# Where GpSimd takes four of the first modulation units, the filter's spectrum is made after the first down product, and block 1's mixer runs in new orders

**Trace summary.** One profiled execution on the slowest core, in us unless ns is written; L12 is line 12 of the kernel. 1 busy time (PEld: TensorE's weight loads), 2 busy tenths in 40 slices (PEclk: granted clock), 3 DMA queues, 4 the chain that ended last, 5 costly groups with the idle time before them and its releaser, 6 DMA issues.

```text
span 2565.6 us, 38654 instructions
## 1 busy us (share of the span) xinstructions
PE 2456.3 (96%) x14366; PEld 2145.3 (84%) x14366; DVE 1516.2 (59%) x2440; ACT 882.0 (34%) x1071; POOL 402.2 (16%) x376
## 2 busy tenths in 40 slices
PE   6998789999999998999999999999999989999999
PEld 4998768999888886877778888878888779998999
DVE  7676556976877765246477776642222264555444
ACT  2443444445222223333232222232222242344443
POOL 0110531221111102332211111011110010001110
PEclk6999898999999999999999999999999999999999
DMA  7778634864655544211125555522222332134455
GB/s 272 262 263 284 218 134 158 274 221 157 222 190 188 183 163 161 74 62 54 66 95 194 193 180 186 165 82 98 98 83 90 108 121 83 66 112 168 164 178 165
DMA packets 79727, 400.08 MB, mean 156 GB/s; under 512 B 8800, under 2 KB 12896, under 8 KB 54432
## 3 DMA queue, kind: packets, MB, share of 16 engines
q1 hardware_dynamic: 77216, 393.39, 44.5%
q0 software_dynamic: 784, 3.15, 0.4%
q10 hardware_dynamic: 1648, 2.47, 0.3%
HBM read 396.88 MB, written 2.10 MB: 156 GB/s over the span
## 4 chain that ended last, share of the span: by engine, by line
PE 84%; DVE 7%; DMA 4%; ACT 3%; issue 2%; POOL 0%; ACTq 0%; SPq 0%; DVEq 0%; POOLq 0%
PE pg L1040 24%; PE pg L1041 24%; PE pg L1042 24%; DMA raw<-w_d 2%; DMA raw<-w_t 2%; PE pg L1099 2%; PE pg L1101 1%; PE pg L1100 1%; PE px L1700 1%; DVE wlo L1769 1%; ACT whi L630 1%; DVE Yl L1927 1%; PE px L1463 1%; ACT whi L635 1%; DVE ada L1808 1%
## 5 line engine op out<-in xcount | busy, mean ns | idle before, releaser
L1040 PE MATMUL pg<-Yh,whi 128*128 128x256 f32 (+1 forms) x2808 | 954.1, 340 | 32.8 <-DVE Yl L1927 22.0
L1041 PE MATMUL pg<-Yl,whi 128*128 128x256 f32 (+1 forms) x2808 | 943.8, 336 | 0.0
L1042 PE MATMUL pg<-Yh,wlo 128*128 128x256 f32 (+1 forms) x2808 | 943.1, 336 | 0.0
L1774 DVE TENSOR_TENSOR wlo<-raw,whi 128x2048 fp32r<-128x2048 f32 (+1 forms) x202 | 415.5, 2057 | 527.1 <-ACT whi L635 526.3
L1040 PEld LDWEIGHTS pg<-Yh,whi 128*128 128x128 f32 x2808 | 541.6, 193 | 100.4 <-issue 30.7
L1042 PEld LDWEIGHTS pg<-Yh,wlo 128*128 128x128 f32 x2808 | 541.4, 193 | 52.5
L1041 PEld LDWEIGHTS pg<-Yl,whi 128*128 128x128 f32 x2808 | 541.9, 193 | 51.1
L635 ACT ACTIVATE whi<-raw 128x2048 fp32r<-128x2048 f32 (+1 forms) x202 | 348.4, 1725 | 570.7 <-PE pg L1042 538.2
L1040 PE MATMUL pg<-Hh,whi 128*128 128x256 f32 (+1 forms) x1056 | 356.4, 338 | 7.3 <-DVE wlo L1774 4.9
L1041 PE MATMUL pg<-Hl,whi 128*128 128x256 f32 (+1 forms) x1056 | 354.6, 336 | 0.0
L1042 PE MATMUL pg<-Hh,wlo 128*128 128x256 f32 (+1 forms) x1056 | 354.5, 336 | 0.0
(11 more groups left out here) (318 smaller groups left out, 2371.2 us busy)
## 6 DMA issues: line engine op xcount, KB each, us to landing
raw<-w_t SPq DMA_DIRECT2D x194, 1024.0 KB, 4.9
ada<-w_ada SPq DMA_DIRECT2D x200, 512.0 KB, 3.6
raw<-w_d SPq DMA_DIRECT2D x96, 704.0 KB, 4.1
ADA<-w_ada SPq DMA_DIRECT2D x16, 512.0 KB, 16.2
NB<-na_bias POOLq DMA_DIRECT2D x8, 256.0 KB, 3.0
X<-x_t ACTq DMA_DIRECT2D x1, 1024.0 KB, 23.4
spectrum<-HF POOLq DMA_DIRECT2D x1, 1024.0 KB, 9.1
X<-ctx_t SPq DMA_DIRECT2D x1, 1024.0 KB, 7.2
```

The lines of the kernel that those rows point to most:

```text
L1040: pe.matmul(out, w_hi, y_hi, start=first, stop=False)
L1041: pe.matmul(out, w_hi, y_lo, start=False, stop=False)
L1042: return pe.matmul(out, w_lo, y_hi, start=False, stop=last)
L1774: dve.tensor_tensor(wlo[:, n % 2, 0:size], raw[:, n % 2, 0:size], whi[:, n % 2, 0:size].bitcast(F32), ALU.subtract)\
```

**Old kernel.**

| | before |
|---|---|
| measured time | 2575.24 us median of 3 (2568.86 to 2575.36) |
| profiled execution, its own time | 2567.29 us |
| its span | 2565.6 us |
| PE busy, DVE busy, ACT busy, POOL busy | 96%, 59%, 34%, 16% |
| 0 to 60 us: PE busy, DVE busy, granted PE clock, moved | 35.58 us, 46.93 us, 0.66, 291 GB/s |
| 100 to 240 us: PE busy, granted clock, moved | 135.77 us, 1.00, 271 GB/s |
| 240 to 320 us: PE busy, granted clock | 62.27 us, 0.87 |
| 320 to 420 us: PE busy, granted clock | 83.69 us, 0.89 |
| chain that ended last | PE 84%, DVE 7%, DMA 4%, ACT 3%, issue 2% |
| GpSimd add into the running sum of squares (L464) | 56 times, mean 1084 ns |

**Reference program.**

```python
def rmsnorm(x, g):
    return x * lax.rsqrt(jnp.mean(x * x, axis=-1, keepdims=True) + EPS) * g

# block 1 (first_block): c_act = silu(c); mod = c_act @ w_ada + b_ada, 9 parts of 1024
y = modulate(rmsnorm(h, norm_ffn1), sh1, sc1)
h = h + 0.5 * gt1 * swiglu(y, w_ffn1_gu, w_ffn1_down)          # 1024 -> 2 x 2816 -> 1024
y = modulate(rmsnorm(h, norm_mix), sh2, sc2)
q, k, v, gu, gv = split(y @ w_in)                               # the mixer: 1024 -> 2560
attn_out = moba_attention(rope(q), rope(k), v)                  # 8 heads, causal, 256 positions
gmlp_out = gmlp_spatial_gating(gelu(gu), gelu(gv), ...)
merged = concat([rmsnorm(attn_out, g_attn_out), rmsnorm(gmlp_out, g_gmlp_out)])
h = h + gt2 * (merged @ w_out)
y = modulate(rmsnorm(h, norm_ffn2), sh3, sc3)
h = h + 0.5 * gt3 * swiglu(y, w_ffn2_gu, w_ffn2_down)
...
# second_block: two layers of 512 rows (256 latent, 256 context); layer 0's mixer has a long
# convolution whose filter comes from a small sine network alone:
def hyena_filter(...):
    h = jnp.sin(freq * (emb @ fw1 + fb1)); h = jnp.sin(freq * (h @ fw2 + fb2))
    h = jnp.sin(freq * (h @ fw3 + fb3));   h = h @ fw4           # 256 x 1024 taps
    h_fwd, h_bwd = h[:, :512] * window, h[:, 512:] * window
...
kf = jnp.fft.rfft(filt, n=2 * length, axis=0)                   # its spectrum
```

**Patch.**

- Four of the first 16 units (9, 11, 12, 13) are multiplied by GpSimd with a copy `CS` of the spread `c`, and summed by ScalarE; VectorE keeps twelve. `x` is loaded ahead of the window, in two halves, and its squares are taken between the sines.
- VectorE's difference for the second weight block moves behind the first norm's loop.
- `HP` is formed by GpSimd instead of VectorE, later. The eight matmuls of 512 columns that make the spectrum become sixteen of 256 columns and move behind the first down product, two groups before the next norm and two inside it; ScalarE scales them out of PSUM instead of VectorE. The DFT table is loaded by GpSimd's queue, later.
- In the mixer, loads of modulation units come one block later, ScalarE's rounding of the next block moves behind `att_pt`, the last one behind the merge norm's root, and the matmuls that sum the merge norm's squares are spread out instead of all standing at the end.
- For the norms `b1_2` and `l0_2` GpSimd adds one square fewer, and TensorE sums it directly.

```diff
...
+POOL_UNITS = (9, 11, 12, 13)
+DVE_UNITS = (0, 1, 2, 3, 4, 5, 6, 7, 8, 10, 14, 15)
...
+BY_TWO = ("b1_2", "l0_2")
...
-    WIN = sb("WIN", [P, 2, 512]); HN = sb("HN", [P, 2, 1024]); HP = sb("HP", [P, 2, 2, 512])
-    DF0 = sb("DF0", [P, 2, 2, 256]); HF = sb("HF", [P, 2, 2, 512])
-
+    WIN = sb("WIN", [P, 2, 512]); HN = sb("HN", [P, 2, 1024]); CS = sb("CS", [P, 1024])
+    HF = nc.alloc_sbuf_tensor_at("HF", [P, 8, 512], F32, offset=y_at)[:, :, 256:512]
+    DF0 = nc.alloc_sbuf_tensor_at("DF0", [P, 8, 512], F32, offset=y_at + 16384)[:, 2:6, 256:512]
+    taps = nc.alloc_sbuf_tensor_at("HP", [P, 22, 512], F32, offset=region)
+    def HP(part):
+        return taps[:, 14 + 4 * part:18 + 4 * part, 256:512]
+    at[0] = region + 43776
...
+        def spectrum_bank(g):
+            return (pg[0][:, 1, :], px[0][:, 0, :], px[0][:, 1, :], pg[1][:, 1, :])[g]
...
-                    if b == 1:
-                        sp.wait_ge(sem["pe_block"], CREDIT + base)
+                    if b == 2:
+                        sp.wait_ge(sem["taps_spectrum"], 4)
                         for t, src in ((ROPE1[:], rope1[:, 0:2]), (ROT1[:], consts[:, 1, :]), (CAU[:, 0:128], causal[:, 0, 0:128]), (CAU[:, 128:384], causal[:, 1, :]), (SW[:], sgu_w), (SBI[:], sgu_b)):
                             sp.dma_start(t, src).then_inc(sem["mix_in"], 16)
-                    for k in range(max(2 * b - 2, 0), 2 * b):
+                    for k in range(max(2 * b - 4, 0), max(2 * b - 2, 0)):
                         unit(0, ADA_BASE["b1_in"] + k)
+                for k in (16, 17):
+                    unit(0, ADA_BASE["b1_in"] + k)
...
-                for c in range(k - 1):
+                for c in range(k - 2 if name in BY_TWO else k - 1):
...
-            pool.wait_ge(sem["filter_done"], 1)
-            pool.dma_start(spectrum_dram, HF[:]).then_inc(sem["spectrum_out"], 16)
-            pool.wait_ge(sem["spectrum_out"], 16)
+            for k, n in enumerate(POOL_UNITS):
+                if k == 0:
+                    pool.wait_ge(sem["c_kept"], 1)
+                pool.wait_ge(sem[f"ada_first{n // 2}"], 32)
+                pool.tensor_tensor(first_unit(n), first_unit(n), CS[:, :], ALU.mult).then_inc(sem["pool_unit"], 1)
+            pool.dma_start(DF0, dft[:, 0:2].rearrange("p a b n -> p (a b) n")).then_inc(sem["dft_in"], 16)
+            pool.wait_ge(sem["taps_used"], 1)
+            pool.wait_ge(sem["lo_ready"], CREDIT + 2)
+            for part, op in ((0, ALU.add), (1, ALU.subtract)):
+                pool.tensor_tensor(HP(part).rearrange("p (a b) n -> p a b n", b=2),
+                                   HN[:, :, 0:512].rearrange("p a (b n) -> p a b n", n=256),
+                                   HN[:, :, 512:1024].rearrange("p a (b n) -> p a b n", n=256), op).then_inc(sem["hp_ready"], 1)
             hidden_lo("b1_gu1")
             sum_squares("b1_1")
             second_lo("b1_in")
+            pool.wait_ge(sem["filter_done"], 4)
+            pool.dma_start(spectrum_dram.rearrange("p a b (c n) -> p (a b c) n", n=256), HF).then_inc(sem["spectrum_out"], 16)
...
-                if name not in SUMMED_NORMS:
+                if name not in SUMMED_NORMS and name != "b1_0":
                     for c in range(k):
                         act.wait_ge(sem["square_used"], base + c - 1 + CREDIT)
                         act.activation(SQ[:, c % 2, 0:tokens], chunks_of(c), ACT.Square).then_inc(sem["square_ready"], 1)
-                if name == "b1_0":
-                    first_two("b1_gu1")
-                if name == "b1_0":
-                    act.preload_act_table(ACT.Sqrt)
+                if name == "b1_1":
+                    keep_spectrum(0)
+                    keep_spectrum(1)
                 act.wait_ge(sem["square_used"], base + k + CREDIT)
                 n = tokens // P
                 act.activation(small[:, 16:16 + n], norm_bank(name)[:, 0, 0:n], ACT.Sqrt, bias=small[:, 0:1], scale=1.0 / D)\
                     .then_inc(sem["rms_ready"], 1)
+                if name == "b1_0":
+                    unit_sum(2)
+                    hi_static(0, BLK)
+                    unit_sum(3)
+                    hi_static(1, BLK)
                 if following:
                     second(following)
                 for c in range(k):
@@ -674,6 +698,9 @@
                         ins = act.activation(Yh8[:, c + post, cols], TMP[:, c % 2, cols], ACT.Identity, bias=shift(c, s)) \
                             if shift else act.activation(Yh8[:, c + post, cols], TMP[:, c % 2, cols], ACT.Copy)
                     ins.then_inc(sem["y_hi"], 1)
+                if name == "b1_1":
+                    keep_spectrum(2)
+                    keep_spectrum(3)
...
+            act.dma_start(X[:, 0:4, 0:256], x_t[:, 0:4, :]).then_inc(sem["x_in"], 16)
+            act.dma_start(X[:, 4:8, 0:256], x_t[:, 4:8, :]).then_inc(sem["x_more_in"], 16)
             act.wait_ge(sem["vec_in"], 16)
             act.activation(cact[:, :], V[:, VEC["c"]:VEC["c"] + 32], ACT.Silu).then_inc(sem["cact_ready"], 1)
 
-            for t, src in ((WIN, window), (DF0, dft[:, 0:2])):
-                act.dma_start(t[:], src).then_inc(sem["window_in"], 16)
-            act.dma_start(X[:, :, 0:256], x_t).then_inc(sem["x_in"], 16)
+            act.dma_start(WIN[:], window).then_inc(sem["window_in"], 16)
+            act.wait_ge(sem["c_spread"], 1)
+            act.activation(CS[:, :].rearrange("p (a n) -> p a n", a=2), px[1][:, :, :], ACT.Copy).then_inc(sem["c_kept"], 1)
+            def unit_sum(k):
+                n, total = POOL_UNITS[k], small[:, 40 + k:41 + k]
+                act.wait_ge(sem["pool_unit"], k + 1)
+                act.activation(first_unit(n), first_unit(n), ACT.Copy, accum_out=total).then_inc(sem["unit_sum"], 1)
+                act.wait_ge(sem["unit_sum"], k + 1)
+                act.activation(MOD[:, n, 0:1], total, ACT.Identity, bias=V[:, VEC["b_mod"] + n:VEC["b_mod"] + n + 1])\
+                    .then_inc(sem["unit_done"], 1)
+            def first_square(c):
+                act.wait_ge(sem["square_used"], c - 1 + CREDIT)
+                act.activation(SQ[:, c % 2, 0:256], X[:, c, 0:256], ACT.Square).then_inc(sem["square_ready"], 1)
             for layer in range(3):
                 act.wait_ge(sem["sine_arg"], layer + 1)
                 act.activation(FS[:, layer, :], FA[:, :], ACT.Sin).then_inc(sem["sine_ready"], 1)
-            act.wait_ge(sem["x_in"], 16)
+                if layer == 1:
+                    act.wait_ge(sem["x_in"], 16)
+                    for c in range(4):
+                        first_square(c)
+            act.wait_ge(sem["x_more_in"], 16)
+            first_square(4)
+            first_square(5)
+            unit_sum(0)
+            unit_sum(1)
+            first_square(6)
+            first_square(7)
+            act.preload_act_table(ACT.Sqrt)
+            def keep_spectrum(g):
+                act.wait_ge(sem["taps_spectrum"], g + 1)
+                act.activation(HF[:, 2 * g:2 * g + 2, :], spectrum_bank(g).rearrange("p (b n) -> p b n", n=256), ACT.Copy, scale=1.0 / 256)\
+                    .then_inc(sem["filter_done"], 1)
...
             for i in range(1, B1_HALVES):
                 h = i - 11
-                if i % 2:
-                    b1_next_hi(i // 2)
                 for k in ((0, 1) if i == 1 else (i,)):
                     if B1_IN[k // 2][0] in ("gv", "q", "k") or k in (16, 17):
                         b1_keep(k)
@@ -830,26 +891,30 @@
                     act.activation(VG[:, i - 9, :], pg[1][:, 0, :], ACT.Copy).then_inc(sem["sgu_vn"], 1)
                 if 0 <= h - 1 < HEADS:
                     att_pt(h - 1)
+                if i % 2 and i < 19:
+                    b1_next_hi(i // 2)
                 if 0 <= h < HEADS:
                     att_exp(h)
+                if i == 18:
+                    act.preload_act_table(ACT.Gelu_apprx_tanh)
                 if 0 <= h - 2 < HEADS:
                     att_out(h - 2)
-                if i == 18:
+                if i == 19:
                     b1_keep(18)
                     act.wait_ge(sem["b1_kept"], b1_kept(17)[1])
                     for c in range(2):
                         act.activation(GU[:, c, :], GU[:, c, :], ACT.Gelu_apprx_tanh).then_inc(sem["gu_ready"], 1)
-                if i == 19:
-                    b1_keep(19)
-                    act.preload_act_table(ACT.Sqrt)
             att_out(7)
+            b1_keep(19)
             for c in range(4):
                 act.wait_ge(sem["gated"], c + 1)
                 act.activation(TMP4[:, c, :], MG[:, 4 + c, :], ACT.Square).then_inc(sem["square_ready"], 1)
+            act.preload_act_table(ACT.Sqrt)
             r, base, _ = NORMS["merge"]
             act.wait_ge(sem["square_used"], base + 8 + CREDIT)
             act.activation(small[:, 16:20], pg[1][:, 1, 0:4], ACT.Sqrt, bias=small[:, 0:1], scale=1.0 / 512)\
                 .then_inc(sem["rms_ready"], 1)
+            b1_next_hi(9)
...
```

(151 more changed lines are left out.)

**Effect.** The kernel now needs 1.2% less time.

The changed kernel takes 2542.16 us (median of 4, 2541.9 to 2546.05) beside 2574.12 us before (median of 4, 2568.86 to 2575.36; the 2575.24 us named earlier is the median of three of them). The ratio is 0.9883, 95% interval 0.9866 to 0.9900: 32 us less by the medians. The profiled execution took 2542.42 us, its span is 2540.7 us (2565.6 us before). The profiled execution of before lies at the fast end of its runs, so the two traces differ by only 24.9 us.

What follows compares the result with a forecast made beforehand. It took TensorE as the bound nearly everywhere (96% busy), but VectorE's chain in the first 55 us. Terms 12 - 1.5 + 3 + 2 + 1.5 = 17 us: from 2575.2 to 2558 us, between 2546 and 2569.

Steps and rivals of the forecast that it cites:

- the mixer's term: In block 1's mixer: 3 us less from the merge norm's sums, perhaps 2 us from rounding and table load moved.
- The rounding and the table load off the tail: In the mixer: moving ScalarE's rounding and a table load off its end gives perhaps 2 us.
- The start: Before the first product: four units, HP, HF and one second-block difference leave VectorE's chain, 12.4 us, taken as 12 us.
- The adverse case at the start: Before the first product: GpSimd slows VectorE's units and halves the gain there, part of an outcome of about 2590 us.
- the slower case: Late ScalarE rounding costs 27 us over nine blocks and GpSimd halves the first gain: about 2590 us; slower had chance 0.05.
- The feared late rounding: In the mixer: ScalarE's rounding, behind the turned attention weights, misses its product, some 3 us in each of nine blocks.
- The sums at the tail: In the mixer: 7.00 us between last square and merge norm's root shrink to fewer sums, 3 us less.
- The moved spectrum: After the first down product: its matmuls take 3.8 us at full clock, mostly inside the norm's waits; charged 1.5 us.
- Two GpSimd adds less: In two norms: one GpSimd add of about 0.8 to 1.1 us leaves each, 1.5 us gained.

**Why the prediction had the direction and not the size.**

The forecast was 2558 us, between 2546 and 2569, from a sum of 17 us; the kernel took 2542.16 us, 32 us less than before.

**The main cause of the outcome.** Two stretches of block 1 gave nearly all of it. The wait ahead of the first product fell by 11.5 us (55.51 to 44.02 us), and the mixer by 15.9 us (124.78 to 108.90 us from its first scaled chunk to the merge norm's root). In the mixer the main cause is the order of the loads: in the kernel before, each weight load stood in the sync queue behind two loads of modulation units, the second of which had to wait until VectorE had used an earlier unit. ScalarE waited 24.5 us in all for weights, and everything behind its rounding waited too. With the order of the loads changed alone, in the kernel before, the waits fell to 2.8 us, the mixer's stretch to 113.93 us and the kernel from 2570.11 to 2557.83 us. The Trainium skill, page "DMA: Bandwidth & Descriptors", section "Anatomy of one DMA — SWDGE (gpsimd) path", says that any wait on a semaphore happens at the issuing sequencer before the DMA is dispatched. The trace agrees, here on SyncE's queue: two unit loads held it for 13.06 us, and the weight load behind them went out only then.

**The step that failed: the mixer's term.** The prediction gave the mixer 3 us for the sums and 2 us for the rounding and the table load, all of it at the tail, and did not price the later unit loads at all. In the chain of waits of the kernel before, a VectorE unit, a load issued on the sync queue and 5.2 to 7.6 us of transfer followed each other block by block. That is a queue held up by another engine, and a change of the order in that queue had to be priced. Measured: 15.9 us instead of 5. Of these, the loads alone give 10.9 us, and 5.0 us are left for everything else in the mixer. Some 6 of the 15.9 us are no shorter waits but faster matmuls: TensorE's busy time in the stretch fell from 103.6 to 97.6 us at a granted clock of 0.97 instead of 0.88. With the loads changed alone it was 100.0 us at 0.90.

**The rounding and the table load off the tail: 2 us forecast, not put back alone.** In the kernel before, a table load of 1.28 us and the mixer's last rounding of 1.80 us stood on the chain shortly ahead of the last attention square; in the changed kernel neither does. Two kernels with loads in time and the other roundings in their old place differ in this: up to that square one took 108.4 us (the kernel before with the loads changed alone) and one 105.3 us (the changed kernel with the other roundings put back). These 3.2 us also hold gelu's new place and the first of the spread sums, so the term is borne out as an order of size and not shown.

**The start: right in size.** Forecast 12 us, measured 11.5 us in the profiled execution (7.0 to 11.5 us over five executions with this start). With all sixteen units back on VectorE the first product starts at 48.88 us, 4.9 us later, near the 5.5 us counted for four units of 1.38 us. The other 6.6 us are near the 6.9 us of `HP`, `HF` and the difference for the second block, which left VectorE's chain; no run put these back. The chain did not end where the prediction had it: VectorE's units end before ScalarE, which now carries the sums and two roundings (1.89 us each) up to the first `Yh`.

**The adverse case at the start: real, but priced too high.** The prediction named GpSimd slowing VectorE's units as a part of the slower case. The units took 1.21 us with and without GpSimd beside them; it is the sine's argument that suffers. In five profiled executions with the shared units its last three steps and the clamp took 1.6, 3.6, 3.8, 3.8 and 5.9 us, and the first product started at 44.0, 45.9, 46.4, 46.7 and 48.5 us. The time added to these steps, with the 0.2 us earlier to 0.5 us later at which they began, gives each start to 0.02 us. Only the changed kernel's own execution, the one behind the 11.5 us, was undisturbed, and that is luck of when a weight landed. The Trainium skill, page "SBUF — State Buffer", section "Who interferes with whom", states that VectorE and GpSimd share a pair of SBUF ports under an exclusive lock, and that a VectorE instruction with two SBUF inputs contends with a GpSimd one that reads SBUF. This agrees with the trace: three steps with two SBUF inputs took 3.48 instead of 1.32 us. The clamp, with one SBUF input, was stretched as well.

**The feared late rounding did not come.** The slower case had ScalarE's rounding, behind the attention's copies, miss its product. With the other roundings back in their old place, loads in time, the mixer took 105.3 instead of 106.0 us up to the last attention square: the place is worth nothing there. When the loads are late it is worth 4.0 us (116.4 against 112.4 us): at the head of a step ScalarE waits for the weights, 21.9 instead of 14.9 us in all, and the attention's copies stand behind it.

**The sums at the tail.** Forecast 3 us. The tail from the last attention square to the root fell from 7.1 to 2.9 us. With the sums put back at the end it took 4.7 us, so the spread is worth 1.8 us there, but only 0.3 us over the whole stretch, as the part ahead of the tail was 1.4 us shorter (104.5 against 106.0 us). In the changed kernel 0.94 us of the sums stand on the chain earlier, ahead of a block of the product; that this is the 1.4 us is not shown. The rest of the 4.1 us goes with the clock: before, sixteen rows of these matmuls took 3.55 us at a granted clock of 0.50, after (0.95) 1.95 us. What brought the higher level was not isolated. It follows neither of the two orders: with only the loads or only the rounding put back the sixteen rows took 3.57 us at 0.50, with both put back 1.98 us at 0.95.

**The moved spectrum: charged 1.5 us, no net loss here, and not free.** From the first product to the mixer's first scaled chunk it is 205.93 us instead of 206.15 us, although the matmuls took about 6.9 us rather than the estimated 3.8 us. The estimate took the 7.63 us of before for time at the low clock, and the granted clock over 39.5 to 47.1 us was 0.81. Half of them fill time in which TensorE waits for the norm's last square. A third group stands between the sums and the turning back of the root: in the changed kernel it took 1.97 us and held the turning back for 0.94 us. From the first sums with the last square to the first scaled chunk it took 2.92 us in four of six executions with this order, and 2.89 us before, where the same steps ran at the low clock. In the other two the granted clock over the group was 0.61 and 0.50, and it took 4.5 and 5.5 us. The group, in the kernel with the sums put back:

```profile
252.11 3.76 PE L1314 MATMUL px<-HP,DF 128*128 128x256 f32 x8
```

**Two GpSimd adds less: 1.5 us forecast, none seen at the first norm.** From the merge norm's root to that of `b1_2` it is 34.45 us instead of 34.21 us. The last rounding, moved behind the merge norm's root, lies in the same stretch; the two were not separated.

**What stays open.** The traces differ by 24.9 us and the medians by 32 us. The profiled execution of before (2567.29 us) is among its fastest runs, and where its slower runs of some 2575 us spend the rest isn't in a trace. The stretch from the first product to the mixer varied between executions with the same code there, from 205.93 to 210.03 us; in the two longest (209.12 and 210.03 us) the spectrum's group at the low clock gives 1.6 and 2.6 us, and why the clock fell there is open. Behind norm `b1_2` the changed kernel's execution took 2.5 us longer: TensorE was busy 5.9 us longer with nearly the same matmuls, at a granted clock of 0.98 instead of 0.99, and idle 3.5 us less. So that is the clock and no new wait; its reason isn't shown.

**What to carry to other kernels.**

When one queue issues both urgent loads and loads whose buffer is freed by a busy engine, look at the queue's own timeline: the wait of the unimportant load is paid by the urgent one behind it. Put the urgent load first and let the others come one step later; here new loop bounds alone gave 12 us. And sum a chain only after asking of each "engine, queue, DMA" sequence in it which wait lets the transfer go, since a change that touches the queue's order can be worth more than the durations it moves: here 10.9 us of the mixer, for a term that the forecast didn't have.

**What the runs showed of the hardware.**

- A GpSimd multiply of 128x1024 float32 with both inputs in SBUF takes 2.35 us. A VectorE step of 64x256 that began in its first 0.2 us ended only 0.1 to 0.3 us behind its end: 2.59 us instead of 0.43 us for a step with two inputs in SBUF, 2.37 us instead of 0.29 us for a clamp with one. VectorE's 128x1024 multiply-and-sum, which reads one input from PSUM, kept its 1.21 us.
- An earlier landing can make a kernel slower: with GpSimd's first multiply at 23.64 instead of 25.23 us, as its unit of weights landed 1.6 us sooner, the first product started 4.5 us later.
- The same 128x1 float32 matmuls took 3.55 us for sixteen rows at a granted clock of 0.50 and 1.95 us at 0.95. The level changed between kernels that differ only in other places, so a short tail has to be compared at equal clocks before its difference is put down to an edit.
